# Weights in transfers of one block instead of two, each with its own slot

## The chip, the cores and the metric

The kernel runs on the 8 cores of one Trainium2 chip, the same program on each with other data; the cores exchange nothing. Each core has its own TensorE (PE), VectorE (DVE), ScalarE (ACT), GpSimd (POOL), SyncE (SP) and 16 DMA engines; the cores are used here in pairs (0 and 1, 2 and 3, and so on), and cores 0 to 3 and 4 to 7 are the two dies. The metric is the device time of the slowest core in microseconds. Before the change it is 572.04 us, the median of 3 runs (571.05 to 572.75).

## The reference

One layer of a transformer block in float32 on x of (1, 256, 2048). A normalised x is projected by one matrix `w_in`; one part of the columns feeds a chunkwise mLSTM of 4 heads (with a causal convolution over q and k and exponential gates), another a differential attention of 4 heads with a block-causal mask of 64 rows. Their outputs, normalised per head, go side by side through `w_out`, and a SwiGLU of width 5632 follows.

```python
def reference(x, norm1_w, w_in, ...):
    h = rms_norm(x, norm1_w[l])
    x = x + mixer(h, l, w_in[l], ..., w_out[l])      # mLSTM heads and attention heads
    h = rms_norm(x, norm2_w[l])
    x = x + swiglu(h, w_gate[l], w_up[l], w_down[l]) # (silu(h @ w_gate) * (h @ w_up)) @ w_down
```

What matters here is the bytes: each core computes 64 rows of the output (a quarter of the sequence) and of these one half of the columns. All that comes before `w_down` it computes in full for its rows, so it reads every weight matrix but half of `w_down`, 182 MB, once from HBM.

## The kernel before

**The stream of weights.** The host lays the weights that a core needs in the order in which they are used, as 348 blocks of 128 partitions by 1024 float32 (524,288 bytes each), and puts two blocks that follow each other into a group: in the tensor `weights` a group is [128, 2, 1024], so that a partition's row of a group is 8,192 bytes in one piece. There are 174 groups. The blocks are, in order: `B_AQK` (32, keys and queries of the attention, a key block and a query block in turn), `B_MQK` (16, keys and queries of the mLSTM), `B_MO` (16, its output gate), `B_AV` (16, the attention's values), `B_OUT_A` (10, a part of `w_out`), `B_MV` (16, the mLSTM's values), `B_OUT_A2` and `B_OUT_M` (6 and 16, the rest of `w_out`), `B_FF` (176, gate and up) and `B_DOWN` (44).

**The ring.** In SBUF `ring` has 14 slots of a group, and `spare` has 4 more that share their place with `ht_hi` and `xn`, which are needed in the first part; they become free after the last `B_MQK` block and after the first `B_MV` group. `slots()` works out beforehand which slot each group goes to and after which group's use it is free. SP sends the transfers in the order of the stream (lines 282 to 296): the first eight go between the four pieces of x, and before each later one SP waits until the semaphore `group_used` has the count at which its slot is free. `x_own`, the rows that the residual needs, is sent after the first `B_OUT_M` group. Each slot has a semaphore of its own for landing, `w_landed`, which each transfer raises by 16.

**Using a block.** On TensorE `take(n)` (line 335) waits for the landing of the group when n is its first block and gives the block's place; `used(n, mm)` (line 342) lets the last matmul of a group's second block raise `group_used`:

```python
g = n // 2
if n % 2 == 0:
    pe.wait_ge(*landed(g))
...
if n % 2:
    mm.then_inc(s.group_used, 1)
```

**The stages.** `attn_qk(k)` uses the two blocks of a group: the key block is first split in two parts of lower precision by ScalarE (`split_high`, line 641, L648) and VectorE (`split_low`, L839), and `keys` (L377, L379, L380) multiplies the parts in 24 matmuls; then `both_halves` (L351) multiplies the query block. `mlstm_qk(k)` uses one block each, half of it by the split and 12 matmuls, half by L395. After these 48 blocks TensorE runs the gate blocks (L351), the attended values (L439, which uses no block), the value blocks (L451), `w_out`, a short chain for the second norm, and then gate, up and down with L351, two matmuls of 64 rows by 512 columns a block, each of which the profile shows as two instructions. The other engines follow by semaphores; several of their waits are on the count of `group_used`, at the ends of stages. There is no planner: the order on each engine is the order of the program.

Of the kernel before, what the change touches and what calls it, by code (L numbers as in the profile page):

```python
# [28 lines left out]
P = 128  # L29
SEQ = 256  # L30
D = 2048
KT = D // P
# [15 lines left out]
CH = 2 * NG  # L48
FS = NG // 2
SLICES = D_FF // (2 * FS)  # L50
KF = D_FF // P
RING = 14
WARM = 24
X_GROUPS = 2
LATE = 6
G_FIRST = 4
SPARE = 4

# [5 lines left out]
B_AQK = 0  # L64
B_MQK = B_AQK + 2 * KT
# [8 lines left out]
BLOCKS = B_DOWN + KF  # L74
GROUPS_W = BLOCKS // 2


def used_after(block):

    return block // 2  # L80


def slots():


    freed = [(-1, n) for n in range(RING)]
    freed += [((used_after(B_MO) - 1, used_after(B_MV))[n // 2], RING + n) for n in range(SPARE)]
    held, order = [0] * (RING + SPARE), []
    for g in range(GROUPS_W):
        first = min(freed)  # L90
        freed.remove(first)
        after, slot = first
        order.append((slot, after, held[slot]))
        held[slot] += 1
        freed.append((g, slot))
    return order
# [40 lines left out]
zeroed ident_ready pair_ready sel_ready tri_ready const_ready dve_step act_step  # L137
par_landed wif_landed bias_landed mask_landed valid_landed own_landed group_used""".split()
Signals = namedtuple("Signals", SIGNALS)


def block_kernel(nc, x_win, x_own, params, gate_bias, gate_w, pad, weights, out):
    ctx = ExitStack()
    with ctx:
        def sb(name, shape, parts=P, dt=F32, stack=ctx):
            return stack.enter_context(nc.sbuf_tensor(name, [parts] + shape, dt))
# [12 lines left out]

        ring = sb("ring", [RING, 2, CH])  # L160

# [4 lines left out]
        first.close()  # L166
        spare = sb("spare", [SPARE, 2, CH])

# [99 lines left out]
        def slot(g):  # L268

            n = SLOTS[g][0]  # L270
            return ring[:, n] if n < RING else spare[:, n - RING]

        def landed(g):

            n, _, before = SLOTS[g]
            return w_landed[n], 16 * (before + 1)
# [4 lines left out]
        @block.sync  # L281
        def _(sp):

            for b in range(4):
                cols = slice(NG * b, NG * (b + 1))
                sp.dma_start(xn[:, :, cols], x_win.rearrange("t p n -> p t n")[:, :, cols]).then_inc(x_landed[b], 16)  # L286
                for g in range(X_GROUPS * b, X_GROUPS * (b + 1)):
                    sp.dma_start(slot(g), weights[g]).then_inc(landed(g)[0], 16)  # L288
            for g in range(4 * X_GROUPS, GROUPS_W):
                if SLOTS[g][1] >= 0:  # L290
                    sp.wait_ge(s.group_used, SLOTS[g][1] + 1)
                sp.dma_start(slot(g), weights[g]).then_inc(landed(g)[0], 16)
                if g == used_after(B_OUT_M):
                    sp.wait_ge(s.group_used, used_after(B_OUT_A))
                    sp.dma_start(own[:], x_own).then_inc(s.own_landed, 16)
            for j in range(2):
                cols = slice(FS * j, FS * (j + 1))
                sp.wait_ge(s.out_ready, j + 1)
                sp.dma_start(out[:, cols], result[:, cols]).then_inc(s.out_stored, 16)
            sp.wait_ge(s.out_stored, 32)  # L300
# [33 lines left out]
        def _(pe):  # L334
            def take(n):

                g = n // 2
                if n % 2 == 0:
                    pe.wait_ge(*landed(g))
                return slot(g)[:, n % 2]  # L340

            def used(n, mm):

                if n % 2:
                    mm.then_inc(s.group_used, 1)

# [24 lines left out]
            def keys(n, k, banks, tiles):  # L371

                pe.wait_ge(s.lo_done, n + 1)
                at = split_place(n)[0]
                for b in range(tiles):
                    dst, c = banks[b // 2][:, W * (b % 2):W * (b % 2 + 1)], slice(at + P * b, at + P * (b + 1))
                    pe.matmul(dst, w_hi[:, c], ht_hi[:, k, :], start=k == 0 and b % 2 == 0, stop=False,  # L377
                              skip_group_check=True)
                    pe.matmul(dst, w_hi[:, c], ht_lo[:, k, :], start=False, stop=False, skip_group_check=True)  # L379
                    mm = pe.matmul(dst, w_lo[:, c], ht_hi[:, k, :], start=False, stop=k == KT - 1, skip_group_check=True)  # L380
                mm.then_inc(s.split_used, 1)
# [214 lines left out]
        def _(act):  # L596
# [44 lines left out]
            def split_high(n):  # L641

                at, cols, block, free = split_place(n)
                g = block // 2
                act.wait_ge(*landed(g))
                if free > 0:
                    act.wait_ge(s.split_used, free)
                act.activation(w_hi[:, at:at + cols], slot(g)[:, block % 2, 0:cols],  # L648
                               ACT.Copy).then_inc(s.hi_done, 1)
# [8 lines left out]
            def attention_step(k):  # L658
                if k == 0:
                    act.wait_ge(s.group_used, used_after(B_MQK))  # L660
                    act.activation(q_n.rearrange("p a d -> p (a d)"), bank[7][:], ACT.Copy).then_inc(s.q_copied, 1)
# [92 lines left out]
            weights_out(0, bank[7], s.w_turned, s.ptm_out)  # L754
            act.wait_ge(s.group_used, used_after(B_OUT_A))
            for j in range(2):
# [6 lines left out]
            attended_out(0, range(G_FIRST, KT // 2), KT // 2)  # L763
            act.wait_ge(s.group_used, used_after(B_OUT_A2))
            for j in range(2):
# [14 lines left out]
            for i in range(SLICES):  # L780
                act.wait_ge(s.group_used, used_after(B_FF + KT * (i + 1)))
                if i >= 2:
                    act.wait_ge(s.hid_ready, i - 1)
                act.activation(silu[:, i % 2, :], bank[FF_BANK[i % 4]][:, 0:FS], ACT.Silu).then_inc(s.gate_act, 1)  # L784

        @block.vector
        def _(dve):
# [48 lines left out]
            def split_low(n):  # L836
                at, cols, block, _ = split_place(n)
                dve.wait_ge(s.hi_done, n + 1)
                dve.tensor_tensor(w_lo[:, at:at + cols], slot(block // 2)[:, block % 2, 0:cols],  # L839
                                  w_hi[:, at:at + cols].bitcast(F32), ALU.subtract).then_inc(s.lo_done, 1)  # L840
# [115 lines left out]

            dve.wait_ge(s.group_used, used_after(B_MO))
            dve.tensor_tensor(raw_q, bank[6][:, 0:HEADS * TAPS].rearrange("p (b s) -> p b s", b=HEADS),
# [93 lines left out]
            dve.wait_ge(s.own_landed, 16)  # L1052
            dve.wait_ge(s.group_used, used_after(B_FF))
            for n in range(2):
# [16 lines left out]
            for i in range(SLICES):  # L1071
# [5 lines left out]
                hidden_out(i)  # L1077
            dve.wait_ge(s.group_used, GROUPS_W)
            for j in range(2):
# [10 lines left out]
def _stream(a, side):  # L1090
# [4 lines left out]
    def cols(c, n):  # L1095
# [10 lines left out]
                             w_out[KT - LATE:], ff, down])  # L1106
    return np.ascontiguousarray(blocks.reshape(GROUPS_W, 2, P, CH).transpose(0, 2, 1, 3))

# [44 lines left out]
```

## Time and profile before

| what | value |
|---|---|
| median of 3 runs | 572.04 us (571.05 to 572.75) |
| span of the profiled execution, slowest core (core 0) | 577.6 us |
| spans of the eight cores | 572.6 to 577.6 us |
| PE busy | 469.3 us (81%), 2428 matmul instructions |
| DVE, ACT, POOL busy | 92.9, 91.5, 6.0 us |
| HBM read | 185.32 MB, 321 GB/s over the span |
| weight transfers | 144 to `ring`, 30 to `spare`, 1024 KB each, landing after 32.5 and 33.6 us in the median |
| packets of all queues | 27048 |

The span runs from the first to the last instruction of a core in one profiled execution; what lies around it in a timed run isn't shown, and the profiled execution was one in which cores 0 to 3 had a lower granted clock for some stretches, so that its slowest core lies 5.6 us over the median. A busy share is a mean over stages: PE is busy all the time in the first 250 us and two thirds of it later. "DMA share" is the mean share of time in which the core's 16 DMA engines have a packet under way. In the chain of waits a DMA piece runs from its issue to its landing, so that it holds the time in the queue as well.

### The profile page before, as it was taken

What the parts mean: (1) busy time and instruction counts of PE and PEld (TensorE: products, weight loads), DVE (VectorE), ACT (ScalarE), POOL (GpSimd) and SP (SyncE); (2) the same over time, 40 slices, a digit from 0 to 9 for tenths busy, and PEclk for the clock granted to TensorE, in tenths of its full rate; (3) what the DMA queues carried; (4) which work ended last, traced back from release to release, by engine and by line L of the source; (5) the groups of instructions that cost most, each with busy time, mean ns of one, the idle gap of its engine ahead of it and who ended that gap; (6) DMA issues with size and microseconds to landing.
All of it is one profiled execution on the core that took longest, in us unless ns stands there. A gap on an engine that the chain in (4) does not pass through costs nothing.

```text
span 577.6 us, 5630 instructions; the slowest of 8 cores (572.6 to 577.6 us)
## 1 busy us (share of the span) xinstructions
PE 469.3 (81%) x2428; PEld 233.3 (40%) x2428; DVE 92.9 (16%) x205; ACT 91.5 (16%) x179; POOL 6.0 (1%) x23
## 2 busy tenths in 40 slices
PE   5889999999999999979999866666656666666665
PEld 5677778895676475333333211111111111111111
DVE  2345355577030000020000000000000000000000
ACT  2246244254333221020000000000000000000000
POOL 4000000000000000000000000000000000000000
PEclk9989999999998888867888899999999999999999
DMA  7999999998999999999999999999999999999994
GB/s 183 310 308 334 334 340 338 327 310 239 318 335 334 339 331 298 342 344 326 338 338 338 338 343 333 339 329 336 337 339 336 340 340 330 333 345 335 341 333 148
DMA packets 27048, 185.95 MB, mean 322 GB/s; under 512 B 3084, under 2 KB 3600, under 8 KB 4752
## 3 DMA queue, kind: packets, MB, share of 16 engines
q1 hardware_dynamic: 26576, 185.35, 96.8%
q10 hardware_dynamic: 448, 0.25, 0.3%
q8 instruction: 19, 0.31, 0.2%
q14 instruction: 5, 0.04, 0.0%
HBM read 185.32 MB, written 0.26 MB: 321 GB/s over the span
## 4 chain that ended last, share of the span: by engine, by line
DMA 52%; PE 45%; DVE 1%; SPq 1%; ACT 1%; issue 0%; DVEq 0%; ACTq 0%
DMA ring<-weights 46%; PE bank L351 18%; DMA spare<-weights 6%; PE bank L451 6%; PE bank L439 5%; PE bank L377 4%; PE bank L379 3%; PE bank L380 3%; PE bank L395 2%; PE bank L356 1%; DVE w_lo L839 0%; PE bank L400 0%; SPq L288 0%; SPq L286 0%; PE bank L401 0%
## 5 line engine op out<-in xcount | busy, mean ns | idle before, releaser
L351 PE MATMUL bank<-ring,work 128*64 128x512 f32 x688 | 175.0, 638 | 71.1 <-DMA ring<-weights 70.2
L351 PEld LDWEIGHTS bank<-ring,work 128*64 128x64 f32 x688 | 45.8, 143 | 192.6 <-DMA ring<-weights 111.6
L351 PE MATMUL bank<-spare,work 128*64 128x512 f32 x192 | 48.5, 629 | 19.6 <-DMA spare<-weights 19.6
L377 PE MATMUL bank<-ht_hi,w_hi 128*128 128x256 f32 x192 | 57.6, 300 | 5.0 <-DVE w_lo L839 4.9
L380 PE MATMUL bank<-ht_hi,w_lo 128*128 128x256 f32 x192 | 54.9, 286 | 0.0
L379 PE MATMUL bank<-ht_lo,w_hi 128*128 128x256 f32 x192 | 54.9, 286 | 0.0
L784 ACT ACTIVATE work<-bank 128x256 f32<-128x256 f32 x11 | 4.2, 383 | 245.4 <-PE bank L351 245.4
L377 PEld LDWEIGHTS bank<-ht_hi,w_hi 128*128 128x128 f32 x192 | 37.4, 195 | 11.6 <-issue 11.3
L379 PEld LDWEIGHTS bank<-ht_lo,w_hi 128*128 128x128 f32 x192 | 37.4, 195 | 0.0
L380 PEld LDWEIGHTS bank<-ht_hi,w_lo 128*128 128x128 f32 x192 | 37.3, 195 | 0.0
L839 DVE TENSOR_TENSOR w_lo<-ring,w_hi 128x1024 fp32r<-128x1024 f32 (+1 forms) x32 | 30.4, 954 | 34.5 <-ACT w_hi L648 34.3
L351 PEld LDWEIGHTS bank<-spare,work 128*64 128x64 f32 x192 | 12.6, 141 | 53.3 <-DMA spare<-weights 31.4
L648 ACT ACTIVATE w_hi<-ring 128x1024 fp32r<-128x1024 f32 (+1 forms) x32 | 26.4, 840 | 33.4 <-PE bank L380 22.0
L1075 DVE TENSOR_TENSOR work<-work,bank 128x256 f32<-128x256 f32 x11 | 4.6, 421 | 168.0 <-ACT work L784 168.0
L439 PE MATMUL bank<-pt,xn 128*128 128x256 f32 x128 | 31.6, 410 | 0.0
L351 PE MATMUL bank<-ring,taps 128*64 128x512 f32 x128 | 31.4, 606 | 0.0
L451 PE MATMUL bank<-ring,work 128*64 128x256 f32 x224 | 28.9, 425 | 0.0
L439 PEld LDWEIGHTS bank<-pt,xn 128*128 128x128 f32 x128 | 26.0, 206 | 6.2 <-issue 2.3
L351 PE MATMUL bank<-ring,heads 128*64 128x512 f32 x96 | 25.8, 700 | 0.0
L451 PEld LDWEIGHTS bank<-ring,work 128*64 128x64 f32 x224 | 17.8, 152 | 10.6 <-issue 0.7
L744 ACT ACTIVATE work<-bank,par 128x256 f32<-128x256 f32 x32 | 13.4, 469 | 30.3 <-PE bank L439 30.3
L1068 DVE COPY work<-bank 128x256 f32<-128x256 f32 x11 | 4.7, 425 | 83.7 <-PE bank L356 83.7
(197 smaller groups left out, 248.3 us busy)
## 6 DMA issues: line engine op xcount, KB each, us to landing
ring<-weights SPq DMA_DIRECT2D x144, 1024.0 KB, 32.5
spare<-weights SPq DMA_DIRECT2D x30, 1024.0 KB, 33.6
xn<-x_win SPq DMA_DIRECT2D x4, 512.0 KB, 19.3
work<-x_own SPq DMA_DIRECT2D x1, 512.0 KB, 9.2
out_part<-work SPq DMA_DIRECT2D x2, 128.0 KB, 1.8
pad_add<-pad ACTq DMA_DIRECT2D x1, 128.0 KB, 13.4
w_if<-gate_w ACTq DMA_DIRECT2D x1, 64.0 KB, 5.7
par<-params ACTq DMA_DIRECT2D x1, 47.0 KB, 3.2
```

Source lines behind the costliest of these rows:

```text
L351: mm = pe.matmul(dst[halves[h], :], lhs, w[:, NG * h:NG * (h + 1)], start=first, stop=last)
L356: mm = pe.transpose(dst[:, P * b:P * (b + 1)], src[:, P * b:P * (b + 1)], ident[:])
L377: pe.matmul(dst, w_hi[:, c], ht_hi[:, k, :], start=k == 0 and b % 2 == 0, stop=False, skip_group_check=True)
L379: pe.matmul(dst, w_hi[:, c], ht_lo[:, k, :], start=False, stop=False, skip_group_check=True)
L380: mm = pe.matmul(dst, w_lo[:, c], ht_hi[:, k, :], start=False, stop=k == KT - 1, skip_group_check=True)
L395: mm = pe.matmul(bank[6][:, TAPS * b:TAPS * (b + 1)], w[:, NG + P * b:NG + P * (b + 1)], taps[:, k, :], start=k == 0 and b == 0, stop=k == ...
L439: mm = pe.matmul(bank[2 + i % 2][:, SEQ * j:SEQ * (j + 1)], xn[:, t, P * k:P * (k + 1)], pt[:, t, SEQ * kind:SEQ * (kind + 1)], start=j == ...
L451: mm = pe.matmul(dst[halves[h], DV * j:DV * (j + 1)], gs[kind][:, k, o:o + T], w[:, NG * h + DV * j:NG * h + DV * (j + 1)], start=k == 0 a ...
L648: act.activation(w_hi[:, at:at + cols], slot(g)[:, block % 2, 0:cols], ACT.Copy).then_inc(s.hi_done, 1)
L744: a = act.activation(gs[kind][:, k, :], bank[2 + i % 2][:, SEQ * j:SEQ * (j + 1)], ACT.Copy, scale=par[:, R_N1 + k:R_N1 + k + 1])
L839: dve.tensor_tensor(w_lo[:, at:at + cols], slot(block // 2)[:, block % 2, 0:cols], w_hi[:, at:at + cols].bitcast(F32), ALU.subtract).then_ ...
L1068: dve.tensor_copy(hidt[:, 4 * i:4 * i + 4, :], bank[H2_BANK[i % 2]][:, 0:2 * P].rearrange("p (k t) -> p k t", t=T)).then_inc(s.hid_out, 1)
```

## The change

Each block becomes a transfer of its own. `RING` is 28 and `SPARE` 8, in slots of half the size (the bytes are the same); `slots()` runs over 348 blocks; the host leaves the blocks in their order, so that a block is 524,288 bytes in one piece and a partition's row 4,096 bytes. SP sends 348 transfers in the same order, four of them after each piece of x where two groups were sent. `take` waits at every block, and the count `block_used` goes up by one at every block, so that a slot is given back when its own block has been used. A key block of `attn_qk`, which had no signal of its own, raises the count at the first of the 24 matmuls, since by then the split has read it. The other engines' waits have the same places, counted in blocks. Each of the now 36 slots has its landing semaphore. The matmuls, the split and their order are unchanged.

```diff
-RING = 14
+RING = 28
-X_GROUPS = 2
+X_BLOCKS = 4
-SPARE = 4
+SPARE = 8
-GROUPS_W = BLOCKS // 2
-def used_after(block):
-    return block // 2
...
     freed = [(-1, n) for n in range(RING)]
-    freed += [((used_after(B_MO) - 1, used_after(B_MV))[n // 2], RING + n) for n in range(SPARE)]
+    freed += [((B_MO - 1, B_MV + 1)[n // 4], RING + n) for n in range(SPARE)]
...
-        ring = sb("ring", [RING, 2, CH])
+        ring = sb("ring", [RING, CH])
-        spare = sb("spare", [SPARE, 2, CH])
+        spare = sb("spare", [SPARE, CH])
...
-            for g in range(4 * X_GROUPS, GROUPS_W):
+            for g in range(4 * X_BLOCKS, BLOCKS):
                 if SLOTS[g][1] >= 0:
-                    sp.wait_ge(s.group_used, SLOTS[g][1] + 1)
+                    sp.wait_ge(s.block_used, SLOTS[g][1] + 1)
                 sp.dma_start(slot(g), weights[g]).then_inc(landed(g)[0], 16)
-                if g == used_after(B_OUT_M):
-                    sp.wait_ge(s.group_used, used_after(B_OUT_A))
+                if g == B_OUT_M:
+                    sp.wait_ge(s.block_used, B_OUT_A)
                     sp.dma_start(own[:], x_own).then_inc(s.own_landed, 16)
...
             def take(n):
-                g = n // 2
-                if n % 2 == 0:
-                    pe.wait_ge(*landed(g))
-                return slot(g)[:, n % 2]
+                pe.wait_ge(*landed(n))
+                return slot(n)
             def used(n, mm):
-                if n % 2:
-                    mm.then_inc(s.group_used, 1)
+                mm.then_inc(s.block_used, 1)
...
-                    pe.matmul(dst, w_hi[:, c], ht_hi[:, k, :], start=k == 0 and b % 2 == 0, stop=False,
-                              skip_group_check=True)
+                    mm = pe.matmul(dst, w_hi[:, c], ht_hi[:, k, :], start=k == 0 and b % 2 == 0, stop=False,
+                                   skip_group_check=True)
+                    if b == 0 and n < KT:
+                        used(B_AQK + 2 * k, mm)
...
-                g = block // 2
-                act.wait_ge(*landed(g))
+                act.wait_ge(*landed(block))
...
-    return np.ascontiguousarray(blocks.reshape(GROUPS_W, 2, P, CH).transpose(0, 2, 1, 3))
+    return np.ascontiguousarray(blocks)
```

## Rows read from the trace of the kernel before

**Rows 1.** The page: span, chain by engine, the hardware queue of the weights.

```profile
span 577.6 us, 5630 instructions; the slowest of 8 cores (572.6 to 577.6 us)
...
q1 hardware_dynamic: 26576, 185.35, 96.8%
...
DMA 52%; PE 45%; DVE 1%; SPq 1%; ACT 1%; issue 0%; DVEq 0%; ACTq 0%
```

**Rows 2.** The list of cores: span and granted clock.

```profile
die 1 (median of its cores): 572.8 us, clock 0.992
```

**Rows 3.** Windows, core 0: length, PE PEld DVE ACT POOL busy, PEclk, DMA share, GB/s.

```profile
14.40:43.00 28.60, 25.07 (x170) 20.09 (x169) 10.40 (x19) 11.07 (x24) 0.00 (x0) 0.94 0.99 308
43.00:124.00 81.00, 80.66 (x612) 67.95 (x611) 40.52 (x77) 35.06 (x59) 0.00 (x0) 1.00 1.00 336
124.00:152.00 28.00, 28.00 (x173) 17.84 (x173) 16.52 (x45) 10.80 (x25) 0.00 (x0) 1.00 0.87 257
152.00:216.00 64.00, 64.00 (x349) 42.67 (x349) 6.11 (x19) 20.36 (x45) 0.00 (x0) 0.87 1.00 337
216.00:230.00 14.00, 14.00 (x102) 8.16 (x100) 0.49 (x3) 2.05 (x5) 0.00 (x0) 0.81 0.99 295
...
300.00:400.00 100.00, 72.86 (x290) 19.48 (x286) 3.38 (x8) 1.53 (x4) 0.00 (x0) 0.94 1.00 336
```

**Rows 4.** Chain of waits, core 0: start us, length us, what it was.

```profile
139.79 9.59 PE bank L351 x44
...
540.79 31.73 DMA ring<-weights
572.57 1.96 PE bank L351 x8
```

**Rows 5.** The same chain at the start.

```profile
32.22 1.07 ACT w_hi L648
33.31 1.24 DVE w_lo L839
...
34.68 0.36 PE bank L377
```

**Rows 6.** Waits from 10 to 60 us, core 0, then core 7: total, times, longest.

```profile
PE bank L377 <- DVE w_lo L839: 4.7, 3, 1.8
...
PE bank L377 <- DVE w_lo L839: 0.9, 2, 0.5
```

**Rows 7.** SP's timeline, core 0: start, length, instructions.

```profile
120.39 14.73 SPq L292 DMA_DIRECT2D ring<-weights  x4
```

**Rows 8.** SP's line L292: 120 to 140 us, then the landing of 300 to 540.

```profile
L292 SPq DMA_DIRECT2D ring<-weights x6: 327/328/328, 120.4 to 138.4; - x6
...
DMA to landing us min/median/max: 5.2/8.0/17.1
...
DMA to landing us min/median/max: 32.4/34.4/38.2
```

**Rows 9.** Windows: first 16 to 20 us, cores 0, 1; then cores 6, 7.

```profile
16.00:20.00 4.00, 2.17 (x15) 1.18 (x14) 1.22 (x1) 1.06 (x1) 0.00 (x0) 1.00 1.06 427
...
16.00:20.00 4.00, 2.93 (x21) 1.91 (x19) 0.05 (x1) 1.06 (x1) 0.00 (x0) 1.00 1.01 236
...
116.00:124.00 8.00, 7.76 (x67) 7.65 (x67) 7.49 (x17) 6.14 (x16) 0.00 (x0) 1.00 0.99 379
...
116.00:124.00 8.00, 7.76 (x67) 7.65 (x67) 7.71 (x18) 6.14 (x15) 0.00 (x0) 1.00 0.84 239
```

**Rows 10.** Windows, 196 to 206 us: the first and last of eight cores.

```profile
196.00:206.00 10.00, 10.00 (x38) 4.88 (x35) 0.00 (x0) 0.84 (x2) 0.00 (x0) 0.81 1.01 342
...
196.00:206.00 10.00, 10.00 (x72) 7.47 (x72) 0.00 (x0) 3.25 (x8) 0.00 (x0) 1.00 1.00 339
```

**Rows 11.** Windows of 14.4 to 43 us, core 6, then core 7.

```profile
14.40:43.00 28.60, 26.19 (x183) 19.95 (x182) 11.88 (x20) 12.36 (x25) 0.00 (x0) 1.00 0.99 302
...
14.40:43.00 28.60, 27.68 (x196) 21.64 (x196) 12.19 (x21) 12.57 (x26) 0.00 (x0) 1.00 1.00 343
```

More of the change, by code:

```diff
@@ L74 @@
 BLOCKS = B_DOWN + KF
-GROUPS_W = BLOCKS // 2
-def used_after(block):
-    return block // 2
 def slots():
     freed = [(-1, n) for n in range(RING)]
-    freed += [((used_after(B_MO) - 1, used_after(B_MV))[n // 2], RING + n) for n in range(SPARE)]
+    freed += [((B_MO - 1, B_MV + 1)[n // 4], RING + n) for n in range(SPARE)]
     held, order = [0] * (RING + SPARE), []
-    for g in range(GROUPS_W):
+    for g in range(BLOCKS):
         first = min(freed)
@@ L137 @@
 zeroed ident_ready pair_ready sel_ready tri_ready const_ready dve_step act_step
-par_landed wif_landed bias_landed mask_landed valid_landed own_landed group_used""".split()
+par_landed wif_landed bias_landed mask_landed valid_landed own_landed block_used""".split()
 Signals = namedtuple("Signals", SIGNALS)
@@ L286, in _ @@
                 sp.dma_start(xn[:, :, cols], x_win.rearrange("t p n -> p t n")[:, :, cols]).then_inc(x_landed[b], 16)
-                for g in range(X_GROUPS * b, X_GROUPS * (b + 1)):
+                for g in range(X_BLOCKS * b, X_BLOCKS * (b + 1)):
                     sp.dma_start(slot(g), weights[g]).then_inc(landed(g)[0], 16)
-            for g in range(4 * X_GROUPS, GROUPS_W):
+            for g in range(4 * X_BLOCKS, BLOCKS):
                 if SLOTS[g][1] >= 0:
-                    sp.wait_ge(s.group_used, SLOTS[g][1] + 1)
+                    sp.wait_ge(s.block_used, SLOTS[g][1] + 1)
                 sp.dma_start(slot(g), weights[g]).then_inc(landed(g)[0], 16)
-                if g == used_after(B_OUT_M):
-                    sp.wait_ge(s.group_used, used_after(B_OUT_A))
+                if g == B_OUT_M:
+                    sp.wait_ge(s.block_used, B_OUT_A)
                     sp.dma_start(own[:], x_own).then_inc(s.own_landed, 16)
@@ L643, in split_high @@
                 at, cols, block, free = split_place(n)
-                g = block // 2
-                act.wait_ge(*landed(g))
+                act.wait_ge(*landed(block))
                 if free > 0:
                     act.wait_ge(s.split_used, free)
-                act.activation(w_hi[:, at:at + cols], slot(g)[:, block % 2, 0:cols],
+                act.activation(w_hi[:, at:at + cols], slot(block)[:, 0:cols],
                                ACT.Copy).then_inc(s.hi_done, 1)
@@ L659, in attention_step @@
                 if k == 0:
-                    act.wait_ge(s.group_used, used_after(B_MQK))
+                    act.wait_ge(s.block_used, B_MQK)
                     act.activation(q_n.rearrange("p a d -> p (a d)"), bank[7][:], ACT.Copy).then_inc(s.q_copied, 1)
@@ L754, in _ @@
             weights_out(0, bank[7], s.w_turned, s.ptm_out)
-            act.wait_ge(s.group_used, used_after(B_OUT_A))
+            act.wait_ge(s.block_used, B_OUT_A)
             for j in range(2):
@@ L763, in _ @@
             attended_out(0, range(G_FIRST, KT // 2), KT // 2)
-            act.wait_ge(s.group_used, used_after(B_OUT_A2))
+            act.wait_ge(s.block_used, B_OUT_A2)
             for j in range(2):
@@ L780, in _ @@
             for i in range(SLICES):
-                act.wait_ge(s.group_used, used_after(B_FF + KT * (i + 1)))
+                act.wait_ge(s.block_used, B_FF + KT * (i + 1))
                 if i >= 2:
@@ L838, in split_low @@
                 dve.wait_ge(s.hi_done, n + 1)
-                dve.tensor_tensor(w_lo[:, at:at + cols], slot(block // 2)[:, block % 2, 0:cols],
+                dve.tensor_tensor(w_lo[:, at:at + cols], slot(block)[:, 0:cols],
                                   w_hi[:, at:at + cols].bitcast(F32), ALU.subtract).then_inc(s.lo_done, 1)
@@ L954, in _ @@
                     attention_step(n - KT)
-            dve.wait_ge(s.group_used, used_after(B_MO))
+            dve.wait_ge(s.block_used, B_MO)
             dve.tensor_tensor(raw_q, bank[6][:, 0:HEADS * TAPS].rearrange("p (b s) -> p b s", b=HEADS),
@@ L1052, in _ @@
             dve.wait_ge(s.own_landed, 16)
-            dve.wait_ge(s.group_used, used_after(B_FF))
+            dve.wait_ge(s.block_used, B_FF)
             for n in range(2):
@@ L1077, in _ @@
                 hidden_out(i)
-            dve.wait_ge(s.group_used, GROUPS_W)
+            dve.wait_ge(s.block_used, BLOCKS)
             for j in range(2):
```

## The prediction

> **What bounds the kernel now.** I read the page first. Core 0 is the slowest core, its span is 577.6 us, and the hardware queue that carries the weights holds the 16 DMA engines busy for 96.8% of it [rows 1]. The chain that ended last is 52% DMA and 45% TensorE: one half of the time each, one after the other [rows 1]. The list of cores comes next: die 1 has a median of 572.8 us, so the profiled execution is a little longer than the median of the timed runs, 572.04 us, which is the span of its better cores [rows 2]. I work out differences on core 0 and take them off 572.04.
>
> Then the windows, stage by stage [rows 3]. Between 43 and 124 us TensorE is busy for 80.66 of 81 us and the DMA engines are busy too, at 336 GB/s: the transfers are filling the ring ahead of TensorE. Between 124 and 152 us the ring is full: TensorE is still busy all the time, and the DMA falls to 257 GB/s, because a slot must be given back before a transfer can go out. From there on the stream runs at 336 to 337 GB/s with a DMA share of 1.00, with one dent on core 0 (216 to 230 us, 295 GB/s, at a granted clock of 0.81). After 300 us TensorE is busy for 73 of 100 us and waits for what lands. So the end is set thus: the moment at which the full ring lets the stream run again (near 150 us), plus the bytes that are left at the stream's rate, plus the work behind the last landing. From 152 us to the last landing at 572.5 us [rows 4] are 420 us; at 337 GB/s these are 142 MB, or 135 transfers of 1.049 MB. Three things can move the end: when TensorE gets to 150 us, the tail, and the rate. One per cent of the rate is 4.2 us, more than the others together, so most of the doubt sits there.
>
> **The change part by part.**
>
> *Head.* Today the first matmul of a pair of blocks waits until the whole group has landed, though it needs the first block alone (the second is used after 24 matmuls of the split). The chain shows it: ScalarE's split starts at 32.22 us, when the group has landed, takes 1.07 us, VectorE's takes 1.24 us, and TensorE starts at 34.68 us and is the chain from there on [rows 5]. In that stretch the stream moves 308 GB/s [rows 3], so the first half is there 0.524 MB / 308 GB/s = 1.7 us earlier, and the second half lands while the first is in use. On core 0 TensorE waits for the split 4.7 us in three waits, of up to 1.8 us, so the 1.7 us can be had; on core 7 it waits 0.9 us in two, and there at most 0.5 us can [rows 6]. Ends: 0 and 1.7 us. The two cores of a pair share what limits the stream (below), so I take a value between, 1.3 us.
>
> *Slots given back by halves.* Bytes in the ring are the same (28 and 8 halves for 14 and 4). In the stretch where the ring is full SP sends four transfers in 14.73 us [rows 7], (14.73 - 0.33) / 3 = 4.8 us apart; half of each could go 2.4 us earlier. When TensorE reaches the faster stage behind it, half a group less is still to come: 0.524 MB / 337 GB/s = 1.56 us. Ends: 0 (if the transfers of that stretch are slow for another reason) and 1.56 us; I take 1.2, near the upper end, as SP's sends there come apart and not in a row. Giving key blocks back at their first matmul lies where the ring isn't full yet: nothing.
>
> *Tail.* After the last landing TensorE runs 8 matmul instructions in 1.96 us [rows 4]; with the last block alone it is 4. That takes off 1.0 us.
>
> *Waits and signals.* TensorE gets 174 more waits and as many signals, of which 32 lie in the part before 150 us where it is the bound. The chain there has 44 matmul instructions in 9.59 us in one piece [rows 4], 11 blocks with a wait at every second one: 0.218 us each, without a gap at the waits. A wait for what has long landed costs nothing to be seen; with the 0.14 us that stands between VectorE's end and the matmul that waits for it, 33.31 + 1.24 to 34.68 [rows 5], 32 of them would be 4.5 us. I take 0. Behind a wait on TensorE stand its own matmuls, and nothing later could have run earlier before, as the wait for the whole group stood ahead of both halves.
>
> *SP.* It issues 348 weight transfers for 174. An issue that isn't held up takes 0.33 us [rows 8], 348 of them 115 us; a block passes in 1.56 us, so SP keeps up, and its order (x pieces between the weights, x_own after the same block) stays. Nothing else is queued behind its waits but its own transfers.
>
> *Rows of 4,096 B.* Each partition's row is half as long, so the weight rows double, from 22,272 to 44,544, and the queue's packets go from 26,576 [rows 1] to 51,632, if a packet is a row and each transfer adds 16 small ones for its signal. What a row costs an engine is hidden if something outside the engines sets the rate. That is what the trace shows: between 16 and 20 us core 0 moves 427 GB/s while its neighbour gets 236, and between 116 and 124 us core 6 moves 379 while core 7, in its dry stretch, takes 239 [rows 9]. Engines that can do 380 to 430 are held at 337 when both cores of a pair pull; there is a fifth of their time to hide in. The nearest row has rows of 4,096 B itself: x_own goes by between 196 and 206 us, and the eight cores move 335 to 347 GB/s there (342 on core 0, 339 on core 7) [rows 10]. So I take no change of rate. Below: if 342 for 337 were due to those rows, 1.4% of 420 us, 5.9 us less. Above: in the stretch of 14.4 to 43 us three pieces of x with rows of 2,048 B pass, and cores 6 and 7 move 302 and 343 [rows 11], 322.5 on average for 337, or 1.2 us lost for 36 more rows an engine, 34 ns a row. 135 transfers with 8 more rows an engine each would then be 37 us. Some of this loss is the start itself, so it is a far end.
>
> The sum: 1.3 + 1.2 + 1.0 = 3.5 us, and 572.04 - 3.5 = **568.5 us**.
>
> **Rivals.**
>
> *The rows and transfers are paid in part (slower).* The mechanism is engine time: each row and each transfer has a share that doesn't shrink with its bytes. For it: a lone transfer of 1 MB takes 5.2 us to land [rows 8], although 427 GB/s would be 2.5 us, so 2.7 us are fixed; and the 34 ns above. Against it: with eleven transfers queued (landing in 34.4 us, at 1.049 MB / 337 GB/s = 3.1 us each [rows 8]) the fixed part is overlapped, or the rate could not be 337. It decides from 3.5 us on, a tenth of the far end; I put it at a quarter, 9 us: 577.5 us. The Trainium skill, page "DMA: Bandwidth & Descriptors", section "Rules for kernel authors", is on this side: for full bandwidth it wants at least 1 MiB in a transfer, and this change goes to half of that; the trace has one transfer of 0.5 MB in a full queue, x_own, and shows no loss at it. Chance 0.24.
>
> *The finer grain doesn't reach the end (no change).* The stretch at 124 to 152 us has transfers that land 8.0 us after issue in the median and 17.1 at most [rows 8] at only 257 GB/s; if the queue was not dry but slow there, neither an earlier TensorE nor an earlier slot helps. Core 7's small waits speak for it too. Then the tail alone is left: 571.0 us. Chance 0.22.
>
> *The shorter transfers stream better.* By the row of x_own above the rate is 1.4% better: 568.5 - 5.9 = 562.6 us. Against it: ten microseconds on one transfer are within the scatter of such windows. The Trainium skill, same page, section "iDMA fabric — 4 AXI ports for 8 engines, asymmetric across TPBs", gives some 702 GB/s for a pair whose two cores both stream with rows of 4 KiB, 351 each; an estimate by this figure is 420 x (1 - 337/351) = 17 us less, or 552 us, and no row here has a stream of such rows alone. Chance 0.12.
>
> **The numbers.** The forecast has 0.42, with its own range of 567 to 570.3. A difference of over 0.3%, 1.7 us, can be told from no change here. Faster: forecast and last rival, 0.54. Same: 0.22. Slower: 0.24. The range goes to 561 below (half of the last rival lies under it) and to 578 above (the slower case reaches on to 605, less than a tenth of the chance).
>
> **What would show it.** Each step has its place in the changed profile. The rate: windows of 300 to 500 us at 336 GB/s or more for the forecast, under 333 for the slower rival, over 340 for the last. Rows: 348 transfers of 512 KB, 51,632 packets in the queue, and landing after some 17 us for 34.4 if the queue holds a number of rows, 34 if it holds bytes. Head: TensorE's wait near 34 us is gone or 1.7 us earlier. Slots: more than 257 GB/s between 120 and 150 us. Tail: 4 matmul instructions, about 1.0 us, behind the last landing. Waits: no gaps at each block near 140 us. I am wrong if the rate in the steady stretch moves by over 1% either way, or if the stream's start after the full ring doesn't move.

## The result: 1.0% slower

The changed kernel takes 577.78 us, the median of 4 runs (577.52 to 578.75), against 572.32 us for the kernel before on the same chip in 4 runs (571.05 to 572.75): a ratio of 1.0100, with a 95% interval of 1.008 to 1.012. The forecast was 568.5 us, faster. The time lies inside the range given, but with the other sign, and it is the time of the first rival (577.5 us).

The page of the changed kernel, profiled execution, which took 577.84 us; it answers to [rows 1] (span, queue of the weights, chain by engine, landing of the transfers to `ring`):

```profile
span 576.1 us, 5828 instructions; the slowest of 8 cores (571.2 to 576.1 us)
...
q1 hardware_dynamic: 51632, 185.36, 97.6%
...
DMA 49%; PE 48%; SPq 1%; DVE 1%; ACT 1%; issue 0%; DVEq 0%; ACTq 0%
...
ring<-weights SPq DMA_DIRECT2D x288, 512.0 KB, 18.8
```

The change does what it says: the same bytes in 51,632 packets for 26,576. The engines are busy for a larger share (97.6% for 96.8%), and the chain still ends half on the DMA.

Windows of the changed kernel, core 0, with the columns of [rows 3]:

```profile
14.40:43.00 28.60, 26.70 (x189) 20.59 (x188) 11.84 (x20) 12.09 (x24) 0.00 (x0) 1.00 0.98 313
43.00:124.00 81.00, 80.57 (x617) 68.84 (x617) 41.36 (x80) 35.97 (x63) 0.00 (x0) 1.00 1.00 330
124.00:152.00 28.00, 28.00 (x165) 17.58 (x164) 14.29 (x40) 10.01 (x21) 0.00 (x0) 1.00 0.99 325
...
300.00:500.00 200.00, 147.28 (x530) 28.95 (x526) 6.76 (x16) 3.07 (x8) 0.00 (x0) 0.94 1.00 332
```

Two things are to be seen. The dent between 124 and 152 us is gone: 325 GB/s for 257. And on core 0 the rate is lower wherever the queue is full, at a DMA share of 1.00: 330 for 336 between 43 and 124 us, and 332 between 300 and 500 us, where [rows 3] have 336 for 300 to 400. In the mean of the eight cores the first of the two hardly differs (332.4 for 333.1), the second does (332.25 for 336.75). The last stage is the long one.

The chain of waits of the changed kernel, core 0 (start, length, what), beside [rows 4, 5]:

```profile
5.55 16.61 DMA ring<-weights
22.18 1.07 ACT w_hi L640
23.27 1.24 DVE w_lo L831
...
24.64 0.35 PE bank L368
...
137.48 9.59 PE bank L342 x44
...
553.41 18.42 DMA ring<-weights
571.88 1.10 PE bank L342 x4
```

The piece of 44 matmul instructions starts at 137.48 us for 139.79, 2.31 us earlier, and has the same length of 9.59 us, with a wait at each block instead of each second. The tail is 1.10 us for 1.96.

One caution on these two profiles. The execution of before whose profile stands ahead has a span of 577.6 us, longer than any of the timed runs it stands beside (572.75 us at most), so a sheet of gains and losses drawn up between the two profiles doesn't give the measured 5.5 us. A time is 1.7 to 1.9 us over the span of the slowest core in every kernel here, and the cores of die 1, at a clock of 0.99, have spans of up to 576.0 us; so the lower clock of cores 0 to 3 doesn't account for the whole of it, and the 572.8 us of die 1 are not what stands behind the 572.04 us, as the prediction read them. The balance is therefore made below, on a chip on which both kernels were profiled and timed one after the other.

### The profile page after: what moved, and what is told of

The parts are those of the page before. It is cut to its first block, busy times and chain, and to the rows that moved or that the text cites. A ratio compares the mean times of both kernels' runs of the same rounds, so it can differ in the third digit from the quotient of the medians.

```text
span 576.1 us, 5828 instructions; the slowest of 8 cores (571.2 to 576.1 us)
## 1 busy us (share of the span) xinstructions
PE 484.3 (84%) x2428; PEld 221.7 (38%) x2428; DVE 92.9 (16%) x205; ACT 91.5 (16%) x179; POOL 6.0 (1%) x23
## 3 DMA queue, kind: packets, MB, share of 16 engines
q1 hardware_dynamic: 51632, 185.36, 97.6%
## 4 chain that ended last, share of the span: by engine, by line
DMA 49%; PE 48%; SPq 1%; DVE 1%; ACT 1%; issue 0%; DVEq 0%; ACTq 0%
DMA ring<-weights 49%; PE bank L342 20%; PE bank L444 5%; PE bank L432 5%; PE bank L368 4%; PE bank L372 3%; PE bank L373 3%; PE bank L388 2%; PE bank L347 1%; PE bank L358 1%; DVE w_lo L831 0%; PE bank L393 0%; SPq L282 0%; SPq L280 0%; PE bank L394 0%
## 5 line engine op out<-in xcount | busy, mean ns | idle before, releaser
L342 PE MATMUL bank<-ring,work 128*64 128x512 f32 x688 | 191.9, 661 | 58.2 <-DMA ring<-weights 56.1
L342 PEld LDWEIGHTS bank<-ring,work 128*64 128x64 f32 x688 | 40.7, 144 | 202.2 <-DMA ring<-weights 160.3
L342 PE MATMUL bank<-spare,work 128*64 128x512 f32 x192 | 53.3, 648 | 16.3 <-DMA spare<-weights 15.9
L342 PEld LDWEIGHTS bank<-spare,work 128*64 128x64 f32 x192 | 10.8, 140 | 56.6 <-DMA spare<-weights 47.4
L432 PE MATMUL bank<-pt,xn 128*128 128x256 f32 x128 | 30.1, 396 | 0.0
L342 PE MATMUL bank<-ring,heads 128*64 128x512 f32 x96 | 24.1, 661 | 0.0
L444 PEld LDWEIGHTS bank<-ring,work 128*64 128x64 f32 x224 | 17.3, 148 | 10.1 <-issue 0.7
## 6 DMA issues: line engine op xcount, KB each, us to landing
ring<-weights SPq DMA_DIRECT2D x288, 512.0 KB, 18.8
```

Source lines behind the costliest of these rows:

```text
L342: mm = pe.matmul(dst[halves[h], :], lhs, w[:, NG * h:NG * (h + 1)], start=first, stop=last)
L432: mm = pe.matmul(bank[2 + i % 2][:, SEQ * j:SEQ * (j + 1)], xn[:, t, P * k:P * (k + 1)], pt[:, t, SEQ * kind:SEQ * (kind + 1)], start=j == ...
L444: mm = pe.matmul(dst[halves[h], DV * j:DV * (j + 1)], gs[kind][:, k, o:o + T], w[:, NG * h + DV * j:NG * h + DV * (j + 1)], start=k == 0 a ...
```

## The experiments

The rate of the last stage had fallen by 1.3% between these two profiles (332.25 GB/s for 336.75 in the mean of the eight cores), and the change had altered three things there: the rows are half as long, there are twice as many transfers, and slots come free one by one. My theory after the result: each row costs an engine a fixed time which the limit of the pair doesn't hide. The rivals: it is the number of transfers; it is the place of the pieces in HBM or SBUF; it is this chip; it is the lag between the two cores of a pair, which the full ring used to level. Every kernel below computes the whole layer. Ratios are against the kernel before on the same chip, with 95% intervals; rates are means over the rows of the eight cores in the window of 300 to 500 us, of which core 0's is shown.

**The same two kernels on other chips.** `e1_before` and `e8_before` are the kernel before, `e5_after` is the changed one.

> The kernel before, unchanged, for a profile that can be set beside the changed kernel's, and for the spans of its cores. In the profile that the prediction was worked on, cores 0 to 3 had a lower granted clock. If the slower stream is the cause (rows or transfers), the windows of 300 to 500 us show 336 to 338 GB/s a core here too, against 330 to 335 in the changed kernel, and the last weights land near 566 us. If the cause is the start (the late core of a pair catches up while the ring is full, and can't any more in the changed kernel), the two cores of a pair end within 2 us of each other here, where they lie 2 to 5 us apart in the changed kernel. Both may hold.

Measured: 577.96 us, ratio 1.0012 [0.9993, 1.0031], rate 336.25 GB/s.

> The changed kernel again, beside the kernel before on one chip. If the rows of 4,096 B are the cause, it is about 1% slower here too, its windows of 300 to 500 us move 330 to 334 GB/s against 335 to 338, and it is ahead of the kernel before by about 1 MB at 152 us and behind it by the last landing. If the difference belongs to the chip and not to the kernel, it is within 0.3% of before.

Measured: 586.41 us against 578.31, ratio 1.0133 [1.0113, 1.0154]. The loss is no accident of the first chip.

> The kernel before on the same chip as the three others, for its profile: 335 to 338 GB/s late in the run, and 46 to 47 MB moved in the first 152 us.

Measured: one execution of 581.29 us, 336.25 GB/s. The windows of 124 to 152 and 300 to 500 us, core 0, of `e8_before`:

```profile
124.00:152.00 28.00, 28.00 (x175) 17.86 (x174) 16.66 (x46) 10.79 (x26) 0.00 (x0) 1.00 0.80 260
300.00:500.00 200.00, 129.29 (x530) 32.94 (x528) 6.77 (x16) 3.06 (x8) 0.00 (x0) 0.99 1.00 337
```

and of `e5_after`:

```profile
124.00:152.00 28.00, 28.00 (x167) 17.63 (x166) 14.75 (x42) 10.41 (x23) 0.00 (x0) 1.00 1.01 330
300.00:500.00 200.00, 140.43 (x520) 27.59 (x520) 6.77 (x16) 3.07 (x8) 0.00 (x0) 0.98 1.00 329
```

Here the balance closes. In the mean of the eight cores the changed kernel has moved more by 152 us (310.4 GB/s for 306.6 from the start, 0.57 MB, 1.7 us) and has a tail shorter by 0.9 us. From 152 us to the last landing are some 420 us, in which the mean rate is 328.25 for 336.25 GB/s: 420 x (336.25 / 328.25 - 1) = 10.2 us more. Together 10.2 - 1.7 - 0.9 = 7.6 us; the medians differ by 8.1 us, and the means of the eight spans, over the timed runs, by 7.7 us (581.2 for 573.5). The granted clock of both windows is nearly the same (0.99 and 0.98), so TensorE is no part of it.

The lag within a pair doesn't tell the two kernels apart. In `e1_before` the two cores of a pair end 1.2 to 2.4 us apart, in `e8_before`, the same kernel, 3.6 to 7.9 us, and in `e5_after` 2.1 to 5.1 us; and the next two kernels, which give their slots back by whole groups as before, lose the rate all the same.

**Short rows in transfers of before's size.** `e2_short_rows` keeps 174 transfers of 1 MB, but in HBM the two blocks of a group lie one behind the other, so that each partition gets two rows of 4,096 B.

```diff
-                sp.dma_start(slot(g), weights[g]).then_inc(landed(g)[0], 16)
+                sp.dma_start(slot(g), weights[g].rearrange("b p c -> p b c")).then_inc(landed(g)[0], 16)
...
-    return np.ascontiguousarray(blocks.reshape(GROUPS_W, 2, P, CH).transpose(0, 2, 1, 3))
+    return np.ascontiguousarray(blocks.reshape(GROUPS_W, 2, P, CH))
```

> The kernel before with rows of 4,096 B and nothing else: 174 transfers of 1 MB, each of 256 rows, slots and signals by groups. If the rows cost the rate, the windows of 300 to 500 us fall from 337 to about 332 GB/s and the time rises by 1.2% of 420 us, 5 us, to about 577. If the number of transfers does (one signal for each engine, less in the queue), the rate stays at 337 and the time at 572. If the start's lag does, also 572, with a dry stretch at 124 to 152 us.

Measured: 589.13 us, ratio 1.0182 [1.014, 1.0223], 48,848 packets, rate 329.9 GB/s. The whole loss of rate is there without one more transfer, and without the gains of the change.

But `e2_short_rows` also changes the order of the bytes in HBM. `e6_apart` leaves HBM as before, 8,192 B in one piece for each partition, and puts the halves in two places of SBUF:

```diff
-        ring = sb("ring", [RING, 2, CH])
+        ring = sb("ring", [2, RING, CH])
...
-            return ring[:, n] if n < RING else spare[:, n - RING]
+            return ring[:, :, n] if n < RING else spare[:, (n - RING) // 2, :, (n - RING) % 2]
```

> The kernel before, 174 transfers of 1 MB whose two rows of 4,096 B for a partition are read from one piece of 8,192 B in HBM but lie apart in SBUF (the two halves of a slot are 14 blocks apart). So the row is short, and the order of the bytes in HBM is that of before. If the short row itself costs the rate (engine time for each row), 329 to 333 GB/s late in the run and 1 to 2% slower, as with the short rows that are also far apart in HBM. If it was the order of the reads in HBM, the rate stays at 337 and the time as before.

Measured: 588.44 us, ratio 1.0165 [1.0144, 1.0187], 48,848 packets, rate 329.6 GB/s. It is no matter on which side the row is cut.

**Many transfers with long rows.** `e3_half_transfers` sends each group as two transfers of 64 partitions each, with rows of 8,192 B.

```diff
-            return w_landed[n], 16 * (before + 1)
+            return w_landed[n], 32 * (before + 1)
...
+            def send(g):
+                for r in (slice(0, T), slice(T, P)):
+                    sp.dma_start(slot(g)[r], weights[g][r]).then_inc(landed(g)[0], 16)
```

> The kernel before with 348 transfers of half a megabyte and rows of 8,192 B: each group goes as two transfers of 64 partitions, slots and signals by groups. If the rows cost the rate, 337 GB/s and 572 us. If the number of transfers does, about 332 GB/s and 577 us. If the start's lag does, 572 us, as the ring is still given back by groups.

Measured: 663, 768, 771 and 785 us, too scattered for a ratio. As a test of the number of transfers it failed: 64 neighbouring partitions do something else, which both theories had left out. A window of the execution of 663 us, core 0:

```profile
43.00:124.00 81.00, 80.07 (x601) 66.35 (x600) 37.30 (x71) 33.53 (x58) 0.00 (x0) 1.00 1.02 235
```

The engines count as busy all the time and move 235 GB/s. `e7_every_second` makes the same cut with every second partition (`slice(r, None, 2)` for r of 0 and 1 in place of the two halves).

> [...] If the row length is the cause, the late rate stays at 336 to 338 GB/s and the time within 0.5% of before. If the number of transfers is, 330 to 333 GB/s and 1% slower. If half-filled partitions spoil the rate in any case, it is far slower, as with 64 neighbouring partitions.

Measured: 577.41 us, ratio 0.9986 [0.9973, 1.0], 29,360 packets, rate 336.1 GB/s. The window of `e7_every_second`, then that of `e6_apart`, core 0:

```profile
300.00:500.00 200.00, 128.28 (x524) 32.39 (x520) 6.77 (x16) 3.06 (x8) 0.00 (x0) 0.99 1.00 336
```

```profile
300.00:500.00 200.00, 126.94 (x520) 32.28 (x516) 6.76 (x16) 3.06 (x8) 0.00 (x0) 0.99 1.00 331
```

So 348 transfers of half a megabyte cost nothing, and 174 with rows cut in two cost what the change costs, and some more, as they lack its gains. The rival of the transfers' number falls; the length of the row is the cause.

**What a row costs.** `e11_rows_2k` has the 174 transfers with four rows of 2,048 B for each partition (the reordering of `e2_short_rows`, in quarters of a group).

> The kernel before, 174 transfers of 1 MB, with rows of 2,048 B (each group as four pieces, one after the other in HBM). With a constant price for each row of about 8 ns an engine the 8,192 B that take 389 ns take 413, so 317 GB/s late in the run and 6% or more on the whole, near 612 us on a chip where before is 578. If a row is hidden as long as the engine alone could do more than 337 GB/s, the rate stays near the 330 of the 4,096 B rows.

Measured: 611.94 us, ratio 1.0571 [1.0544, 1.0597], 93,392 packets, rate 314.1 GB/s. The time is what the price of a row from the runs before gave, and the rate is 1% under its 317. Window, core 0:

```profile
300.00:500.00 200.00, 125.15 (x494) 31.89 (x496) 6.35 (x15) 2.69 (x7) 0.00 (x0) 0.97 1.00 313
```

**One part of the change alone.** `e4_mixed` has the gains without most of the price: the first 42 groups and the last go as two halves with slots given back by the block (rows of 4,096 B, lying 8,192 B apart in HBM), and all others as before.

```diff
+def halved(g):
+    return g < 42 or g == GROUPS_W - 1
...
+                if halved(g):
+                    for h, done in enumerate((landed(g)[0], second(g)[0])):
...
+                        sp.dma_start(slot(g)[:, h], weights[g][:, h]).then_inc(done, 16)
```

> The fine grain only where it was meant to help: the first 42 groups and the last one go as two transfers of 4,096 B rows, are landed and given back by blocks; the 131 groups between keep one transfer of 1 MB in rows of 8,192 B. If the lower rate of short rows or of many transfers is all that stands against the change, the late stream is back at 337 GB/s and the forecast's 3.5 us are had: 568 to 569.5 us. If the lag between the cores of a pair that the full ring used to level is the larger part, the late cores end 2 to 5 us after their neighbours here too, and the time is 571 to 574.

Measured: 581.91 us, ratio 1.0063 [1.0041, 1.0085]. Windows, core 0:

```profile
43.00:124.00 81.00, 80.57 (x615) 68.60 (x614) 41.04 (x79) 35.16 (x60) 0.00 (x0) 1.00 1.01 314
124.00:152.00 28.00, 28.00 (x168) 17.68 (x168) 15.19 (x43) 10.29 (x22) 0.00 (x0) 1.00 0.99 320
300.00:500.00 200.00, 131.91 (x528) 33.49 (x524) 6.77 (x16) 3.06 (x8) 0.00 (x0) 0.97 1.00 337
```

The late rate is whole again (336.5 GB/s in the mean), and the dent is filled (320 on core 0). But between 43 and 124 us it moves 314 GB/s where the changed kernel had 330, and by 152 us it is not ahead (305.0 GB/s from the start in the mean, 306.75 in `e1_before`): rows of 4,096 B that lie 8,192 B apart in HBM went slower still, and no run separates this from what else is new here. What the dent gave had been lost while the ring was filled. This doesn't explain the whole time: the profile is of the shortest execution (579.03 us), and the median lies 3.9 us over that of before.

**Turning it round.** If short rows cost, long ones should pay. Four kernels, built from the changed one, send transfers of one, two or four blocks, each in one piece in HBM; the list says how many blocks, and slots are given back by the transfer.

```diff
 # e9_long_rows: rows of 16,384 B for gate, up and down
+    return [2] * (B_FF // 2) + [4] * ((BLOCKS - B_FF) // 4 - 1) + [2, 2]
 # e10_fine_where_used: rows of 4,096 B for 6 early groups, 10 near the dent, and the last
+    fine = list(range(6)) + list(range(32, 42)) + [BLOCKS // 2 - 1]
+    return [n for g in range(BLOCKS // 2) for n in ((1, 1) if g in fine else (2,))]
 # e12_both: the early ones of e10_fine_where_used, then the long ones of e9_long_rows
+    fine = list(range(6)) + list(range(32, 42))
+    first = [n for g in range(B_FF // 2) for n in ((1, 1) if g in fine else (2,))]
+    return first + [4] * ((BLOCKS - B_FF) // 4 - 1) + [2, 1, 1]
 # e13_long_rows_short_end: long rows for gate and up alone
+    return [2] * (B_FF // 2) + [4] * ((B_DOWN - B_FF) // 4) + [2] * (KF // 2 - 1) + [1, 1]
```

> The other way: from the first gate-and-up block on (block 128) four blocks go as one transfer of 2 MB in rows of 16,384 B, but for the last four, which go in twos; before that, groups of two as in the kernel before. If each row has its own price (some 8 ns an engine, from 389 ns for 8,192 B at 336.5 GB/s and 397 ns for two of 4,096 B), the late stream rises to 339 to 341 GB/s and the time falls by 2 to 4 us, 0.4 to 0.7%. If the price starts only below 8,192 B, the rate stays at 337 and the time is the same, or up to 0.3% worse through slots of 2 MB.

Measured: 578.94 us, ratio 1.0008 [0.9982, 1.0033], rate 339.1 GB/s, 18,800 packets. The rate rose as expected, the time did not fall. Its chain, slowest core (6), ends on TensorE; the window of that last piece stands behind it, with the columns of [rows 3]:

```profile
557.82 2.17 another core or an unknown queue
560.04 14.02 PE bank L353 x48
```

```profile
560.00:574.06 14.06, 13.99 (x48) 4.07 (x48) 0.00 (x0) 0.00 (x0) 0.00 (x0) 0.74 0.31 125
```

With four blocks in a transfer TensorE has twelve blocks left to do in one piece at the end on cores 1 and 6, and eight on the others: 48 matmul instructions in 14.02 us here. A part of these is the clock. In the wait ahead of the piece the granted clock of core 6 falls to 0.50, the lower of its two levels (1.2 GHz), stays there until 563 us and is 0.81 behind that; core 4, at 1.00, does its last 32 in 7.11 us, by which 48 would take 10.7.

> Blocks of their own, as in the changed kernel (0.5 MB in one piece in HBM, given back by themselves), for the first 6 groups, groups 32 to 41 (the stretch in which the ring is full) and the last group alone; 8,192 B rows elsewhere. If the fine grain gives what the changed kernel shows at 152 us (1.1 MB ahead, 3 us) and a shorter tail (0.9 us), and short rows are all its cost, this is 0.4 to 0.7% faster than before. If the head's and the slots' gain is lost again later, it is the same as before, or faster by the tail alone (0.15%).

Measured: 578.43 us, ratio 0.9988 [0.997, 1.0006]; by 152 us it has moved 308.1 GB/s in the mean for 306.6 to 306.75 in the profiles of before, a lead of 0.2 MB.

> Both edits: blocks of their own for the first 6 groups, groups 32 to 41 and the last two blocks, transfers of 2 MB in rows of 16,384 B from block 128 on. If each gives its part, 0.8 to 1.3% faster than before; if longer rows give nothing, as the version with the fine grain alone.

Measured: 578.60 us, ratio 0.9989 [0.9965, 1.0013], rate 339.6 GB/s.

> Rows of 16,384 B (transfers of 2 MB) for the gate and up blocks alone, groups of two in rows of 8,192 B before them and for the down blocks, and the last two blocks each by itself. The version with long rows up to the end moved 339.5 GB/s late in the run for 336.5 and was no faster, as TensorE had 12 blocks left when the last weights landed. If that end is where its gain went, this one is 0.4 to 0.7% faster than before (80% of 3.6 us, and 0.7 us of the tail). If the rate's gain is lost elsewhere (slots of 2 MB, or a clock that falls in longer waits), it is the same as before.

Measured: 578.31 us, ratio 0.9999 [0.9979, 1.0018], rate 338.9 GB/s. The mean of the eight spans, over the timed runs, is 571.9 us for 572.8 of before (`e12_both` has 571.9 too, `e9_long_rows` 572.6), but the slowest core of a run has 576.5 for 576.4 in the mean, and that is what is timed. Why the 0.85% of the rate (339.1 for 336.25), by the 275 to 350 us in which long rows stream some 2 to 3 us, reached the slowest core in none of the three kernels is not settled: the end of `e9_long_rows` shows one way in which it is lost, and `e13_long_rows_short_end`, which has two single blocks at its end, shows that there is another. Two things in the profiles bear on it. The higher rate is there from 300 us on only: between 216 and 300 us, where the long rows stream already, the three kernels move 333.3 to 335.8 GB/s in the mean of the eight cores, for 334.3 to 336.9 in the three profiles of before. And the granted clock, which the expectation named, does fall: 0.86 to 0.88 in the mean between 300 and 500 us, for 0.99 in `e1_before` and `e8_before`. It isn't what holds the end of `e13_long_rows_short_end`, where it is 1.00 from 550 to 560 us on all cores. None of the four beats the kernel before.

## Why the prediction was wrong

**The step that failed** is "*Rows of 4,096 B.*", and in it the sentence "So I take no change of rate". It was wrong in its argument and in its nearest row, and the row at the far end had the right sign, at some four times the size.

- The argument was that a row's cost is hidden, because engines that can do 380 to 430 GB/s are held at 337 when both cores of a pair pull [rows 9]. The runs show the reverse: with the pair held all the time, the rate goes with the length of the row. A way to see the price is the time an engine takes for 8,192 B, 16 x 8,192 B = 131,072 B divided by the mean rate of a core:

| row | kernel | GB/s | ns for 8,192 B | ns for each row more |
|---|---|---|---|---|
| 16,384 B | `e9_long_rows` | 339.1 | 386.5 | |
| 8,192 B | `e8_before` | 336.25 | 389.8 | 3.3 / 0.5 = 6.6 |
| 4,096 B | `e6_apart` | 329.6 | 397.7 | 7.9 / 1 = 7.9 |
| 2,048 B | `e11_rows_2k` | 314.1 | 417.3 | 19.6 / 2 = 9.8 |

  Seven to ten nanoseconds a row, though a spare fifth had been counted on. The first and the last row of the table are from another chip than the two between; there `e10_fine_where_used`, whose rows in this window are 8,192 B, moved 335.5 GB/s (390.7 ns), by which the long row gives 8.3 ns and the shortest 8.9 ns for each row more. So whether the price rises toward short rows, as the last column has it, is not shown. That an engine is slowed by its partner does not mean that it has free time: a share of 1.00 at 337 GB/s said that it was occupied. How the price of a row and the limit of the pair add up in the hardware, and where on a packet's way the time goes, is not shown by these runs. The Trainium skill, page "DMA: Bandwidth & Descriptors", section "Why small descriptors are slow (HBM only)", puts a fixed cost of about 3 cycles on each packet inside the engine; with the 850 MHz of its section "Where 436 GB/s comes from", taken as the clock of these cycles, that is an estimate of 3.5 ns, and 135 x 8 of them would be 3.8 us. The sign agrees with these runs, the size is two to three times larger here.

- The row that I took, x_own's ten microseconds [rows 10], could not have shown it. One transfer of half a megabyte has 8 rows of 4,096 B an engine for 4 of 8,192 B, by the prices above 4 x 8 = 32 ns in 10,000, 0.3%, or 1 GB/s, where the eight cores differ by 12.

- The term behind it was set up rightly, with a price that was too high: 135 transfers with 8 more rows an engine at 34 ns were the 37 us of the far end. At 8 to 9.5 ns they are 8.6 to 10.3 us; 9.5 is from the changed kernel itself (131,072 / 328.25 - 389.8), and the 10.2 of the balance are of the same rate. Between the first two profiles (332.25 for 336.75) it is 5.3 ns and 5.7 us, under the caution above. The 34 ns from [rows 11] held the start of the stream too: 36 rows at 9 ns are 0.3 us of the 1.2 lost there.

**The other steps**, by what the profiles show:

- *Head*: the piece at 139.79 us came 2.31 us earlier on core 0, for the 1.3 of the sum. In the mean of the eight cores it is 1.9 us (136.3 for 138.2), and 1.5 us on the chip of the balance (137.2 for 138.7). TensorE's last wait of this kind in the chain ends at 24.6 us instead of 34.7.
- *Slots given back by halves*: right. The stretch of 124 to 152 us moves 325 GB/s on core 0, 324 in the mean for 278 (and 327.5 for 283.8 on the chip of the balance). Head and slots together were put at 2.5 us: by the bytes moved up to 152 us they are 1.7 us on the chip of the balance, and 314.6 for 306.6 GB/s in the first profiles, 1.2 MB or 3.6 us.
- *Tail*: 0.86 us less, for 1.0.
- *Waits and signals*: the 44 matmul instructions in 9.59 us before and after; taken at 0, found at 0.
- *SP*: still nothing is late by it; the queue is full in the last stage, with 18.8 us from issue to landing.
- *What would show it*: the number of packets was met, and the landing, 18.8 us where 17 stood for a queue that holds a number of rows and 34 for one that holds bytes. Neither is settled by it: the landing is 23.1 us in `e2_short_rows` and 26.0 in `e7_every_second`. The rate on core 0, 332 GB/s, is under the 333 that was named as the mark of the slower rival. The sign of being wrong that the prediction gave itself came, a rate that moves by over 1%: 1.3% between the first two profiles, 2.4% on the chip of the balance.

**The rivals.** The first one's time was met at 577.5 us, and its mechanism in one half: rows have a share that doesn't shrink, transfers have none that shows. It decides from 3.5 us on, and on the chip of the balance it has some 10. The Trainium skill, page "DMA: Bandwidth & Descriptors", section "Rules for kernel authors", stood on its side with a transfer of at least 1 MiB; `e7_every_second` shows no loss at half of that in a full queue. So that rule pointed the right way for a reason that these runs don't bear out. "The finer grain doesn't reach the end" falls: the dent was filled and nearly half of the tail went. "The shorter transfers stream better" falls with the x_own row; the 702 GB/s for a pair with rows of 4 KiB, cited from the Trainium skill's section "iDMA fabric — 4 AXI ports for 8 engines, asymmetric across TPBs", are not reached by any kernel here (two cores of a pair with such rows move 654 to 666).

## What to carry to other kernels

When a stream of DMA sets the end, price the rows first: rows more on one engine times their fixed time, here 7 to 10 ns each, over the whole stream, against gains that come once, at its start and at its end. A rate held by a shared limit didn't hide such a price here, and a short window with few extra rows can't rule it out; work out beforehand how large the effect would be in the row that you lean on. If a transfer must be cut, interleaved partitions keep the rows whole, which cost nothing here.

## What was not expected of the hardware

- Cutting a transfer of 128 partitions into two of 64 neighbouring ones took the kernel from 578 to between 663 and 785 us (235 GB/s between 43 and 124 us at a DMA share of 1.02), while cutting it into the even and the odd partitions cost nothing (ratio 0.9986), with the same number of transfers, packets and bytes. Which partitions a transfer touches decides; why was not tried.
- The kernel before takes 572.3 us on the chip of the first comparison, and 578.0, 578.3, 578.2 and 579.3 us on four others, a spread as large as the effect. A comparison across chips would have shown nothing here.
- The time is that of the slowest of eight cores, 1.7 to 1.9 us over its span in every kernel, and the spans of one execution of the kernel before lie as far as 8.6 us apart (570.9 to 579.5 us in `e8_before`). A gain of 1 us in the mean of the cores, as in `e13_long_rows_short_end`, does not show in it.
